# The MLP's second product by one level of Strassen's algorithm, over pairs of token tiles

### Which function is being tuned?

```
x = x + concat(NSA attention, mLSTM)(rms_norm(x) @ w_in) @ w_out
x = x + cross_attention(rms_norm(x), memory)
x = x + square(relu(rms_norm(x) @ mlp_w1)) @ mlp_w2      # the change is in this "@ mlp_w2"
```

### What was edited?

The prompt's part of the product is done for pairs of token tiles (tiles 0 and 1, then 2 and 3). The 32 blocks of the hidden dimension are cut in two halves of 16 (`QS`), and the output columns in two halves of 512. For each pair and each q of 0 to 15 there are a 2x2 arrangement of hidden blocks A(i, j) (tile i of the pair, block q + 16 j) and a 2x2 arrangement of weight blocks B(j, h) (block q + 16 j, column half h). In place of the eight matmuls of this 2x2 by 2x2 product there are seven, of sums of blocks, into seven PSUM banks that gather over the 16 q. VectorE forms the four sums of hidden blocks (for two q at a time, into `S`, which lies in `hnf`) and the four sums of weight blocks (into `T`, which lies in `hTf`), both double buffered. After the 16 steps of a pair, VectorE combines the seven banks into the four 128x512 pieces of `x`, with one bank copied to `scr` by ScalarE first. The sample rows keep their four groups, 4 matmuls at each even q, into the eighth bank, with the column half 0 in the first pass and 1 in the second.

Since both column halves of two blocks are needed at once, a chunk of weights now holds blocks 2i, 2i+1, 2i+16 and 2i+17 at all 1024 columns, and all eight chunks are loaded twice in a layer (`w2_0` to `w2_7`, then `again_0` to `again_7`).

```diff
-ORDER += ["wkv", "wqo", "mc0", "mc1"] + [f"w1_{i}" for i in range(8)] + [f"w2_{i}" for i in range(8)]
+ORDER += ["wkv", "wqo", "mc0", "mc1"] + [f"w1_{i}" for i in range(8)] + [f"{n}_{i}" for n in ("w2", "again") for i in range(8)]
...
         def mlp_out(l):
...
+            QS = FF // P // 2
+            BANK = {n: i for i, n in enumerate(("11", "12", "S2", "S1", "S3", "S4", "22"))}
+            SAMPLES = 7
+
+            def done(n):
+                if n % QS == QS - 1:
+                    return parts, 7 * (n // QS + 1)
+                return used, n + 1 - n // QS
+            names = [f"{n}_{i}" for n in ("w2", "again") for i in range(QS // 2)]
+            read_at.update({n: done(2 * i + 1) for i, n in enumerate(names)})
+            T = [[hTf[:, 2048 * b + 512 * i:2048 * b + 512 * i + 512] for i in range(4)] for b in range(2)]
+            S = [[hnf[:, 1024 * b + 256 * i:1024 * b + 256 * i + 256].rearrange("p (q t) -> p q t", q=2) for i in range(4)]
+                 for b in range(2)]
...
             @block.tensor
             def _(pe):
+                for n in range(2 * QS):
+                    pair, q = n // QS, n % QS
...
+                    t, s_ = T[n % 2], [a[:, q % 2, :] for a in S[n // 2 % 2]]
+                    if q % 2 == 0:
+                        arrived(pe, names[n // 2])
+                        if n == QS:
+                            pe.wait_ge(x_rows, 1)
+                        for g in range(4):
+                            j, d = g // 2, g % 2
+                            ins = nc.tensor.matmul(ps[NS * g:NS * g + NS, SAMPLES, :], hf[:, q + d + QS * j, SEQ:TOK],
+                                                   weights(n + d, j, pair), start=(q == 0), stop=(q == QS - 2))
...
+                    for name, a, b in (("11", A(0, 0), B(0, 0)), ("12", A(0, 1), B(1, 0)), ("S2", s_[1], t[1]),
+                                       ("S1", s_[0], t[0]), ("S3", s_[2], t[2]), ("S4", s_[3], B(1, 1)),
+                                       ("22", A(1, 1), t[3])):
+                        if n == QS:
+                            pe.wait_ge(*((ev, BANK[name] + 1) if name != "11" else (kept, 1)))
+                        if name == "S2":
+                            pe.wait_ge(tok, n + 1)
+                            pe.wait_ge(acts, n // 2 + 1)
+                        ins = nc.tensor.matmul(ps[:, BANK[name], :], a, b, start=(q == 0), stop=(q == QS - 1))
+                        if q == QS - 1:
+                            ins.then_inc(parts, 1)
+                    if q < QS - 1:
+                        ins.then_inc(used, 1)
...
             @block.scalar
...
+                for pair in range(2):
+                    act.wait_ge(parts, 7 * pair + 1)
+                    if pair:
+                        act.wait_ge(ev, 7)
+                    nc.scalar.copy(part_sum, ps[:, BANK["11"], :]).then_inc(kept, 1)
...
             @block.vector
...
+                def hidden_sums(n):
...
+                    link(nc.vector.tensor_tensor(a, A(1, 0), A(1, 1), ALU.add))
+                    link(nc.vector.tensor_tensor(b, a, A(0, 0), ALU.subtract))
+                    nc.vector.tensor_tensor(c, A(0, 0), A(1, 0), ALU.subtract)
+                    nc.vector.tensor_tensor(d, A(0, 1), b, ALU.subtract).then_inc(acts, 1)
+
+                def weight_sums(n):
...
+                    link(nc.vector.tensor_tensor(a, B(0, 1), B(0, 0), ALU.subtract))
+                    link(nc.vector.tensor_tensor(b, B(1, 1), a, ALU.subtract))
+                    nc.vector.tensor_tensor(c, B(1, 1), B(0, 1), ALU.subtract)
+                    nc.vector.tensor_tensor(d, B(1, 0), b, ALU.subtract).then_inc(tok, 1)
+
+                def sums(n):
+                    if n >= 2:
+                        dve.wait_ge(*done(n - 2))
+                    if n % 2 == 0:
+                        arrived(dve, names[n // 2])
+                        hidden_sums(n)
+                    weight_sums(n)
...
+                def add_parts(pair):
...
+                    dve.wait_ge(kept, pair + 1)
+                    read("11", add(X[0][0], part_sum))
+                    ready("12")
+                    read("12", add(X[0][0], part("12")))
+                    ready("S2")
+                    read("S2", add(part_sum, part("S2")))
+                    link(add(X[0][1], part_sum))
+                    ready("S1")
+                    add(X[0][1], part("S1"))
+                    read("S1", add(X[1][1], part("S1")))
+                    ready("S3")
+                    read("S3", add(part_sum, part("S3")))
+                    add(X[1][1], part_sum)
+                    link(add(X[1][0], part_sum))
+                    ready("S4")
+                    read("S4", add(X[0][1], part("S4")))
+                    ready("22")
+                    read("22", add(X[1][0], part("22")))
+                for n in range(2 * QS):
+                    sums(n)
+                    if n % QS == QS - 1:
+                        add_rows(n // QS)
+                        if n > QS:
+                            add_parts(1)
+                    if n == QS:
+                        add_parts(0)
```

More of the change, by code:

```diff
@@ L297, in fill_ring @@
                 dst = ring[:, s, :]
-                if n in CH_AT:
-                    at, w = CH_AT[n]
+                if n.replace("again", "w2") in CH_AT:
+                    at, w = CH_AT[n.replace("again", "w2")]
                     src = din["wst"][bass.ds(l, 1), at:at + P * w].rearrange("a (p w) -> (a p) w", p=P)
@@ L2159, in mlp_out @@
         def mlp_out(l):
[L2161 to L2164, removed]
-            block = new_stage()
+            acts, tok, used, rows_done, parts, ev, kept, x_rows = [sem(f"mlp2_{n}") for n in
+                ("hidden_sums", "weight_sums", "products", "samples_ready", "parts_ready", "parts_added", "part_copied",
+                 "samples_added")]
@@ new lines, in mlp_out, with hidden, weights @@
+            S = [[hnf[:, 1024 * b + 256 * i:1024 * b + 256 * i + 256].rearrange("p (q t) -> p q t", q=2) for i in range(4)]
+                 for b in range(2)]
+            part_sum = scr[:, 0:512]
+            block = new_stage()
+            def hidden(pair, q, i, j, n=1):
+                t = 2 * pair + i
+                return hf[:, q + QS * j:q + QS * j + n, t * P:t * P + P]
+            def weights(n, j, h):
+                return slot(names[n // 2]).rearrange("p (j q d) -> p j q d", j=2, q=2)[:, j, n % 2, 512 * h:512 * h + 512]
@@ L2167, in _ @@
             @block.tensor
             def _(pe):
[L2169 to L2187, removed]
+                for n in range(2 * QS):
+                    pair, q = n // QS, n % QS
+                    A = lambda i, j: hidden(pair, q, i, j)[:, 0, :]
+                    B = lambda j, h: weights(n, j, h)
+                    t, s_ = T[n % 2], [a[:, q % 2, :] for a in S[n // 2 % 2]]
[7 more added lines that the diff above has]
+                                                   weights(n + d, j, pair), start=(q == 0), stop=(q == QS - 2))
+                        if q == QS - 2:
+                            ins.then_inc(rows_done, 1)
+                    for name, a, b in (("11", A(0, 0), B(0, 0)), ("12", A(0, 1), B(1, 0)), ("S2", s_[1], t[1]),
[11 more added lines that the diff above has]
+                        ins.then_inc(used, 1)
@@ L2196, in _ @@
                 link = dve_chain(dve)
[L2197 to L2202, removed]
+                def hidden_sums(n):
+                    pair, q = n // QS, n % QS
+                    A = lambda i, j: hidden(pair, q, i, j, 2)
+                    a, b, c, d = S[n // 2 % 2]
+                    link(nc.vector.tensor_tensor(a, A(1, 0), A(1, 1), ALU.add))
+                    link(nc.vector.tensor_tensor(b, a, A(0, 0), ALU.subtract))
+                    nc.vector.tensor_tensor(c, A(0, 0), A(1, 0), ALU.subtract)
+                    nc.vector.tensor_tensor(d, A(0, 1), b, ALU.subtract).then_inc(acts, 1)
@@ new lines, in weight_sums @@
+                def weight_sums(n):
+                    B = lambda j, h: weights(n, j, h)
+                    a, b, c, d = T[n % 2]
+                    link(nc.vector.tensor_tensor(a, B(0, 1), B(0, 0), ALU.subtract))
[9 more added lines that the diff above has]
+                    weight_sums(n)
@@ new lines, in add_rows, with ready, read @@
+                def add_rows(pair):
+                    cols_ = slice(512 * pair, 512 * pair + 512)
+                    dve.wait_ge(rows_done, pair + 1)
+                    sum_groups(x[0:NS, TP, cols_], 512, onto=True)(link, dve, ps[:, SAMPLES, :]).then_inc(x_rows, 1)
+                def add_parts(pair):
+                    X = [[x[:, 2 * pair + i, 512 * h:512 * h + 512] for h in range(2)] for i in range(2)]
+                    part = lambda name: ps[:, BANK[name], :]
+                    add = lambda o, a: nc.vector.tensor_tensor(o, a, o, ALU.add)
+                    def ready(name):
```

(8 more changed lines are left out.)

### Where does the old version spend its time?

How to read it: one execution, slowest core, us unless ns; L and a number is a source line. 1 busy time by engine, 2 the same in 40 slices (tenths; PEclk the granted TensorE clock), 3 DMA queues, 4 the chain that set the end, 5 groups by cost and what they waited for, 6 DMA issues and landing times. The chain is left out here.

```text
span 2598.8 us, 32013 instructions
## 1 busy us (share of the span) xinstructions
PE 2371.0 (91%) x11130; PEld 1502.7 (58%) x11130; DVE 854.9 (33%) x2258; ACT 502.3 (19%) x1202; POOL 154.0 (6%) x277
## 2 busy tenths in 40 slices
PE   6999999979577999999979999999795689999997
PEld 5746767545245888544366457765453468884443
DVE  2534444943353111000035434368333531110000
ACT  1302322630121111000032023236302221110000
POOL 0001113200000000000000001232000000000000
PEclk9999999889778999999989999988897689999999
DMA  5112242245204122210031223422461042112200
GB/s 211 68 65 91 82 130 84 76 162 218 74 9 162 65 76 87 79 65 33 0 151 68 71 96 89 124 84 64 162 227 65 9 166 93 65 65 79 71 27 41
DMA packets 81196, 237.27 MB, mean 91 GB/s; under 512 B 13721, under 2 KB 56026, under 8 KB 70562
## 3 DMA queue, kind: packets, MB, share of 16 engines
q1 hardware_dynamic: 62082, 180.08, 19.3%
q0 software_dynamic: 12544, 41.96, 5.1%
q10 hardware_dynamic: 6432, 13.36, 1.5%
HBM read 223.29 MB, written 20.40 MB: 94 GB/s over the span
## 5 line engine op out<-in xcount | busy, mean ns | idle before, releaser
L354 PE MATMUL ps<-hT,ring 128*128 128x272 f32 x2560 | 590.3, 393 | 0.9 <-DVE hT L513 0.9
L354 PEld LDWEIGHTS ps<-hT,ring 128*128 128x128 f32 x2560 | 487.3, 191 | 101.8 <-ACT hT L466 1.4
L2181 PE MATMUL ps<-ring,arena 128*128 128x512 f32 (+1 forms) x1280 | 472.4, 595 | 2.2 <-DVEq L241 2.2
L2181 PEld LDWEIGHTS ps<-ring,arena 128*128 128x128 f32 (+1 forms) x1280 | 200.1, 174 | 273.5 <-issue 273.5
L354 PE MATMUL ps<-ring,hT 128*128 128x512 f32 (+6 forms) x1216 | 333.1, 477 | 0.0
L354 PEld LDWEIGHTS ps<-ring,hT 128*128 128x128 f32 (+1 forms) x1216 | 168.8, 167 | 157.8 <-issue 147.7
L698 PE MATMUL ps<-ring 128*128 128x256 f32 x1024 | 253.0, 389 | 0.5 <-issue 0.5
L698 PEld LDWEIGHTS ps<-ring 128*128 128x128 f32 x1024 | 187.4, 192 | 48.2 <-issue 25.3
L567 DVE TENSOR_TENSOR x<-ps,x 128x512 f32<-128x512 f32 x32 | 22.1, 692 | 474.6 <-PE ps L2181 451.3
L2145 DVE TENSOR_SCALAR arena<-ps 128x272 f32<-128x272 f32 x64 | 28.3, 442 | 405.9 <-PE ps L354 405.9
L267 POOL DMA_DIRECT2D ring<-in_cx x128 | 68.9, 539 | 1428.6 <-issue 1428.6
(11 more groups left out here) (365 smaller groups left out, 2149.8 us busy)
## 6 DMA issues: line engine op xcount, KB each, us to landing
ring<-in_wst SPq DMA_DIRECT2D x50, 2048.0 KB, 8.7
ring<-in_cx SPq DMA_DIRECT2D x128, 128.0 KB
ring<-in_cx POOLq DMA_DIRECT2D x128, 128.0 KB, 2.3
ring<-in_kx POOLq DMA_DIRECT2D x128, 64.0 KB, 2.1
ring<-in_kx SPq DMA_DIRECT2D x128, 64.0 KB, 1.8
ring<-in_mkv SPq DMA_DIRECT2D x4, 2048.0 KB, 9.9
out_win_s<-in_win SPq DMA_DIRECT2D x16, 508.0 KB, 19.8
ring<-in_cT SPq DMA_DIRECT2D x2, 2048.0 KB, 7.6
```

The lines of the kernel that those rows point to most:

```text
L354: ins = nc.tensor.matmul(bank[rows, 0:n], a, b, start=(m < groups), stop=(m >= len(mms) - groups))
L2181: ins = nc.tensor.matmul(ps[g * NS:g * NS + w, bank(half, t), :], hf[:, 8 * c + f, t * P:t * P + w], wt[:, f, :], start=(c == 0 and f < gr ...
```

### How long did it take before?

| | |
|---|---|
| time, median of 3 runs | 2598.32 us (2593.63 to 2603.81) |
| time of the profiled execution | 2600.5 us |
| its span | 2598.8 us |
| TensorE busy | 2371.0 us, 91% of the span |
| VectorE busy | 854.9 us, 33% |
| ScalarE busy | 502.3 us, 19% |
| DMA | 237.27 MB, mean 91 GB/s |
| mean granted TensorE clock | 0.94 of full speed |

### Did it help?

The edit saved 1.7% of the run time.

| | before | after |
|---|---|---|
| median | 2597.51 us (4 runs) | 2554.31 us (4 runs, 2546.12 to 2556.94) |
| ratio, 95% interval | | 0.9829 [0.9805, 0.9852] |
| span of the profiled execution | 2598.8 us | 2554.9 us |

A second measurement, in five rounds, gave 2557.31 against 2597.43 us, 0.9842 [0.9821, 0.9863]. Forecast: 2556 us.

A forecast was written before the change was run, and what follows sets the result against it. TensorE, busy 91% of the span and without slack in this stage, was taken as the bound. Per layer 24.6 - 1.8 - 1.0 - 0.7 = 21.1 us, 42.2 us for two, gave 2556 us; range 2544 to 2580 us.

The forecast's parts named there:

- 32 products fewer: TensorE in the changed stage: 224 matmuls per layer, 192.1 us, in place of 219.5 us.
- sample sections: Sample-row matmuls on TensorE: 16 sections of 4 at 1.22 us, 19.5 us per layer in place of 16.6.
- wait at the start: Step 0 of the stage: TensorE waits 1.8 us for VectorE's first sums; bounds 0 and 4.7 us.
- change of pairs: Step 16: TensorE waits 1.0 us for banks and sums behind VectorE's 11 additions; bounds 0 and 7.9 us.
- tail: End of the stage: VectorE's last additions end 3.5 us after the last product, 0.7 us more than before.
- weights: Loading 32 MB more costs nothing: a chunk lasts 13.2 us, a 2 MB transfer lands 7.6 us after issue.
- clock: TensorE's granted clock stays 1.00 in the stage, cost 0; from above 6.8 us per layer.
- rival 1: Short sample sections don't get shorter, 16 x 2.08 us: 27.5 us back, 2584 us; chance 0.08.
- rival 2: VectorE's sums come late in every step, even steps waiting 1.8 us, odd 1.2: 2652 us; chance 0.05.
- rival 3: Clock falls inside the stage from small idle times as banks change and waits come: 2662 us; chance 0.03.
- the rule beside it: Skill page's rule: going through PSUM banks each iteration made small idle times and the clock fell repeatedly; gain would be lost.
- rival 4: Weights come late in the stage, a chunk taking 17.4 us against 13.2: 50 us per layer, 2657 us; chance 0.03.

The follow-up runs named there:

- stage with eight: Changed kernel with eight plain products per step into four banks and no VectorE sums; 2600.19 us, ratio 1.0005 to the kernel before.

### Why was the prediction right?

The time was forecast as 2556 us and measured as 2554.31 and 2557.31. By its steps, per layer:

| term | forecast | measured |
|---|---|---|
| 32 products fewer | -27.4 us | -27.4 us (stage with eight 238.90 us, against 238.7) |
| sample sections | +2.9 us | +2.7 us (1.21 us each) |
| wait at the start | 1.8 us | 1.66 us; gone with work put ahead of it |
| change of pairs | 1.0 us | 0.15 us |
| tail | +0.7 us | +0.29 us |
| weights | 0 | 0, also at twice the transfers |
| clock | 1.00 | 1.00 |
| sum | -21.1 us | -22.6 us |

The mechanism was right; two terms were mis-sized. At the change of pairs and in the tail I gave each VectorE operation 0.72 us. Only those that wait for the operation just ahead take that; the others follow after 0.60 us. In the changed kernel the 11 additions took 2431.69 to 2439.38, 7.7 us and not 7.9, and the sums ahead of them began 0.1 us earlier than I had it and were 0.4 us shorter, so the bank of "S4" came free some 0.8 us earlier:

```profile
2431.69 0.69 DVE L2264 TENSOR_TENSOR x<-scr,x 128x512 f32<-128x512 f32 x1
...
2437.96 1.42 DVE L2264 TENSOR_TENSOR x<-ps,x 128x512 f32<-128x512 f32 x2
2438.73 1.10 PE L2211 MATMUL ps<-ring,hn 128*128 128x512 f32 x2
```

TensorE lost 0.08 us there and 0.07 us in the next step. Of the 0.4 us by which the tail's growth came out smaller, 0.2 us is the same shorter spacing; a product that ended 0.07 us later (6.17 us behind the start of step 31, not 6.1) and an old tail of 2.91 us, not 2.84, make up most of the rest.

That the time came within 2 us of the forecast is in part luck. The two terms alone are 1.3 us per layer off, the gain in the traces was 45.1 us and not 42.2, and the runs of the changed kernel lie between 2546 and 2561 us.

The Trainium skill, page "VectorE: DVE Perf Modes", section "Two Vector instructions with no wait between them", says that only some instructions, by the partitions where their operands start, are held until all earlier ones have finished. Here the trace agrees for those that aren't held: where nothing is waited for, they start 0.08 us before the end of the one before. No row here shows the held case by itself. The same page's section "The DRAIN you can't avoid" says, from eight copies with and without a semaphore behind each, that the semaphore costs nothing. Here the trace agrees for one that is only counted up (line 2246 does so, and the next operation starts 0.61 us after it, 2329.63 to 2330.24), and not for one that is also waited for: 0.72 against 0.60 us from start to start.

The rivals. Sample sections did shrink (rival 1). Late sums would have cost even more than I said (rival 2: 2652 us forecast, 2674 measured with the sums one step later). The waits in ordinary steps were as in the rival, 1.8 and 1.2 us against 1.68 and 1.28; what it left out was the jam behind the additions at step 16, the clock that fell there, and the longer tail. A clock that falls as banks change in every step (rival 3, and the rule beside it) didn't show: it was 1.00 throughout the stage in every kernel but two, in which TensorE stood idle for longer stretches: 3.7 us at step 16 with the sums one step later, and up to 14.5 us at a time with each chunk four times (0.79 and 0.80 over the stage). Weights (rival 4) have room for twice the traffic; only at four times it did they decide. I had VectorE busy for about 125 us more per layer; it was 118.5 us, as its sums took less than I had worked out.

What isn't settled: the last 1.2 us between the gain in the stages and the span's. It is within the 3.9 us that two profiles of the changed kernel differ by, and no run here tells whether any of it belongs to the change.

### What carries over to other kernels?

Where one engine is busy without a gap and another has room, the gain of trading its work for the other's can be worked out from the spacing of records, if the helping work gets a window of a whole step: the same sums cost 2.1 us per layer with two buffers (waits of 1.66 and 0.15 us, and a tail 0.29 us longer than before), and 56 us more when they start one step later (54 in the stage, 2.5 in the tail). What is left lies at the edges of the pipeline: the first step, whose sums nothing covers, the changes, and the last additions. Work that needs no sums put first, and the last two steps interleaved bank by bank, took most of these edges away (a tail of 0.80 us is left), and with fewer changes between full and narrow matmuls brought another 14 us for the two layers.

### What did the hardware show that I had not expected?

Two transfers of 2 MB run side by side without slowing TensorE or VectorE: 260 GB/s in the stage, with TensorE's busy time the same to 0.02 us. A stretch in which TensorE idled 1.1 to 1.5 us in every step kept its clock at 1.00, and at the one idle of 3.7 us it fell to 0.50, in both layers (six records in 4.28 us, not 2.84). VectorE's operations overlap by 0.08 us where the second doesn't wait for the first; a wait for the operation just ahead costs 0.12 us, also where its result isn't read.
